# Strassen's scheme in the FFN up products, with block sums on GpSimd

### What is the reference?

```python
FFN_HIDDEN = 2816
def conv_ffn(h, w_up, conv_w, conv_b, w_down):
    up = h @ w_up                       # 512x1024 @ 1024x5632
    gate = causal_dwconv(up[..., :FFN_HIDDEN], conv_w, conv_b)
    val = up[..., FFN_HIDDEN:]
    return (jax.nn.silu(gate) * val) @ w_down

# per layer i:
f = conv_ffn(rms_norm(x, ffn_pre_g[i]), ffn_w_up[i], ffn_conv_w[i], ffn_conv_b[i], ffn_w_down[i])
x = x + rms_norm(f, ffn_post_g[i])
```

### What does the change do?

The first four pairs of each FFN stay as they were, save that the side tile is no longer scaled by the tokens' norm (the norm behind the FFN gets an equivalent epsilon). From the fifth pair on, 18 pairs in each layer, gate and side channels are taken as a 2x2 matrix of blocks: channels (gate, side) by halves of the inner size, against the inner halves by halves of the tokens (256 columns). Seven block products, in Winograd's form, replace eight; a block product is 4 blocks of the inner size by 3 matmuls of 256 columns, 84 matmuls for a pair. GpSimd makes four 128x512 sums of weight blocks per pair, and the product of side and silu. ScalarE and VectorE split 3.5 weight units for a pair in place of 2; ScalarE copies three block products out of PSUM, and VectorE adds five half tiles of 128x256. The split of the hidden tiles moves for the most part into the down product, and two more `w_raw` places are added. GpSimd also makes the sums of token blocks once in each layer, during the four plain pairs.

```diff
@@ the order of uses of the five weight slots @@
+    PLAIN = 4
+    FP = FT - PLAIN
+    FAST = [range(U_UP[layer] + 2 * PLAIN, U_DOWN[layer]) for layer in range(DEPTH)]
+    PRODUCTS = 7
+    READ = {"A11 A12": 2, "S3 S2": 4, "S4 A22": 6, "S1": 7}
...
@@ gpsimd @@
+            def weight_sums(layer, i):
+                n, u = FP * layer + i, FAST[layer].start + 2 * i
+                a11, a12 = raw(u)[:, 0:HALF_D], raw(u)[:, HALF_D:]
+                a21, a22 = raw(u + 1)[:, 0:HALF_D], raw(u + 1)[:, HALF_D:]
+                s1, s3, s2 = s_one[:, n % 2, :], s_two[:, 0, :], s_two[:, 1, :]
+                pool.wait_ge(raw_landed[RAW_PLACE[u + 1]], RAW_COUNT[u + 1])
+                if n >= 2:
+                    pool.wait_ge(s1_lo_done, n - 1)
+                pool.tensor_tensor(s1, a21, a22, ALU.add).then_inc(s_made, 1)
+                pool.wait_ge(raw_landed[RAW_PLACE[u]], RAW_COUNT[u])
+                if n >= 1:
+                    pool.wait_ge(ss_lo_done, n)
+                pool.tensor_tensor(s3, a11, a21, ALU.subtract).then_inc(s_made, 1)
+                pool.wait_ge(s_made, 4 * n + 1)
+                pool.tensor_tensor(s2, s1, a11, ALU.subtract).then_inc(s_made, 1)
+                pool.wait_ge(s_made, 4 * n + 3)
+                pool.tensor_tensor(a21, a12, s2, ALU.subtract).then_inc(s_made, 1)
+            def gate(layer, i):
+                n, t = FP * layer + i, PLAIN + i
+                pool.wait_ge(summed_up, SUMS * n + SUM_C22)
+                pool.wait_ge(act_done, FT * layer + t + 1)
+                pool.tensor_tensor(hid[:, t, :], side[:], acc[:], ALU.mult).then_inc(gated_done, 1)
...
+            for layer in range(DEPTH):
+                block_sums(layer)
+                weight_sums(layer, 0)
+                for i in range(FP):
+                    if i + 1 < FP:
+                        weight_sums(layer, i + 1)
+                    if i:
+                        gate(layer, i - 1)
+                gate(layer, FP - 1)
@@ scalar @@
+            def aa_high(layer, i):
+                n, u = FP * layer + i, FAST[layer].start + 2 * i
+                act.wait_ge(raw_landed[RAW_PLACE[u]], RAW_COUNT[u])
+                slot_free((n, "A11 A12"))
+                nc.scalar.activation(w_hi[slot((n, "A11 A12"))][:], raw(u), ACT.Copy).then_inc(aa_hi_done, 1)
...
+                for i in range(FP):
+                    n, t, more = FP * layer + i, PLAIN + i, i + 1 < FP
+                    if i == 0:
+                        t_high(layer, 3)
+                    act.wait_ge(prod_done, PRODUCTS * n + 1)
+                    if n:
+                        act.wait_ge(summed_up, SUMS * (n - 1) + SUM_C11)
+                    nc.scalar.copy(p1[:], bank[pair_bank(layer, i, AT_P1)][:, 0:HALF_T]).then_inc(copied, 1)
+                    if i:
+                        gate_conv(layer, t - 1)
+                    s1_high(layer, i)
+                    if more:
+                        aa_high(layer, i + 1)
+                    else:
+                        splits_to(U_DOWN[layer] + 1)
+                    act.wait_ge(prod_done, PRODUCTS * n + 3)
+                    if n:
+                        act.wait_ge(summed_up, SUMS * (n - 1) + SUM_C22)
+                    nc.scalar.copy(p7[:], bank[pair_bank(layer, i, AT_P7)][:, 0:HALF_T]).then_inc(copied, 1)
+                    if i:
+                        gate_silu(layer, t - 1)
+                    if more:
+                        ss_high(layer, i + 1)
+                    else:
+                        splits_to(U_DOWN[layer] + 2)
+                    act.wait_ge(prod_done, PRODUCTS * n + 4)
+                    nc.scalar.copy(p6[:], bank[pair_bank(layer, i, AT_P1)][:, 0:HALF_T]).then_inc(copied, 1)
+                    if more:
+                        sa_high(layer, i + 1)
+                    else:
+                        splits_to(U_DOWN[layer] + 3)
+                    if i >= FP - FIRST:
+                        hid_high(layer, i - FP + FIRST + 1)
...
@@ vector @@
+            def sa_low(layer, i):
+                n, u = FP * layer + i, FAST[layer].start + 2 * i
+                at = slot((n, "S4 A22"))
+                dve.wait_ge(sa_hi_done, n + 1)
+                nc.vector.tensor_tensor(w_lo[at][:], raw(u + 1), w_hi[at][:].bitcast(F32), ALU.subtract).then_inc(sa_lo_done, 1)
+            def s1_low(layer, i):
+                n = FP * layer + i
+                at, cols = slot((n, "S1")), slice(n % 2 * HALF_D, (n % 2 + 1) * HALF_D)
+                dve.wait_ge(s1_hi_done, n + 1)
+                nc.vector.tensor_tensor(w_lo[at][:, cols], s_one[:, n % 2, :], w_hi[at][:, cols].bitcast(F32),
+                                        ALU.subtract).then_inc(s1_lo_done, 1)
...
+            def last_sums(layer, i):
+                n = FP * layer + i
+                dve.wait_ge(copied, COPIES * n + COPY_P6)
+                dve.wait_ge(prod_done, PRODUCTS * (n + 1))
+                nc.vector.tensor_tensor(pu[:], p6[:], bank[pair_bank(layer, i, AT_P5)][:, 0:HALF_T], ALU.add).then_inc(summed_up, 1)
+                dve.wait_ge(summed_up, SUMS * n + SUM_U)
+                nc.vector.tensor_tensor(late, pu[:], bank[pair_bank(layer, i, AT_P3)][:, 0:HALF_T], ALU.add).then_inc(summed_up, 1)
+                dve.wait_ge(summed_up, SUMS * n + SUM_C12)
+                whole = cpad[:, CW - 1:CW - 1 + T]
+                nc.vector.tensor_tensor(whole, whole, r_row[:, 0, :], ALU.mult).then_inc(gate_in, 1)
+                nc.vector.tensor_tensor(side[:, HALF_T:], pu[:], p7[:], ALU.add).then_inc(summed_up, 1)
...
+                for i in range(FP):
+                    n, t, more = FP * layer + i, PLAIN + i, i + 1 < FP
+                    if i == 0:
+                        t_low(layer, 3)
+                    else:
+                        last_sums(layer, i - 1)
+                        gate_taps(layer, t - 1)
+                    s1_low(layer, i)
+                    dve.wait_ge(copied, COPIES * n + COPY_P1)
+                    dve.wait_ge(prod_done, PRODUCTS * n + 2)
+                    dve.wait_ge(tap_done, 2 * (HID0[2 * layer] + t))
+                    nc.vector.tensor_tensor(early, p1[:], bank[pair_bank(layer, i, AT_P2)][:, 0:HALF_T], ALU.add).then_inc(summed_up, 1)
+                    if more:
+                        aa_low(layer, i + 1)
+                        ss_low(layer, i + 1)
+                        sa_low(layer, i + 1)
+                    else:
+                        splits_to(U_DOWN[layer] + 3)
+                    if i >= FP - FIRST:
+                        hid_low(layer, i - FP + FIRST + 1)
+                    dve.wait_ge(copied, COPIES * n + COPY_P6)
+                    dve.wait_ge(prod_done, PRODUCTS * n + 6)
+                    dve.wait_ge(gated_done, HID0[2 * layer] + t)
+                    nc.vector.tensor_tensor(side[:, 0:HALF_T], p6[:], bank[pair_bank(layer, i, AT_P7)][:, 0:HALF_T],
+                                            ALU.add).then_inc(summed_up, 1)
+                last_sums(layer, FP - 1)
+                gate_taps(layer, FT - 1)
+                for k in range(3, FT):
+                    splits_to(U_DOWN[layer] + k + 1)
+                    hid_low(layer, k + 2)
@@ tensor @@
+            def block(layer, i, part, late, which, x_hi, x_lo, start, stop):
+                n = FP * layer + i
+                at = slot((n, part))
+                dst = bank[pair_bank(layer, i, which)][:, 0:HALF_T]
+                for k in range(KT // 2):
+                    cols = slice(late * HALF_D + k * P, late * HALF_D + (k + 1) * P)
+                    last = three(dst, w_hi[at][:, cols], w_lo[at][:, cols], x_hi[:, k, :], x_lo[:, k, :],
+                                 start and k == 0, stop and k == KT // 2 - 1, skip_group_check=not start)
+                last.then_inc(prod_done, 1)
...
+            def up_pair(layer, i):
+                n = FP * layer + i
+                t_hi, t_lo = ([t_part(hs, h, k) for k in range(4)] for hs, h in ((hs_hi, h_hi), (hs_lo, h_lo)))
+                pe.wait_ge(aa_lo_done, n + 1)
+                bank_free(layer, i, AT_P1)
+                block(layer, i, "A11 A12", 0, AT_P1, quarter(h_hi, 0, 0), quarter(h_lo, 0, 0), True, True)
+                bank_free(layer, i, AT_P2)
+                block(layer, i, "A11 A12", 1, AT_P2, quarter(h_hi, 1, 0), quarter(h_lo, 1, 0), True, True)
+                pe.wait_ge(ss_lo_done, n + 1)
+                if i == 0:
+                    pe.wait_ge(t_lo_done, 4 * layer + 2)
+                bank_free(layer, i, AT_P7)
+                block(layer, i, "S3 S2", 0, AT_P7, t_hi[0], t_lo[0], True, True)
+                pe.wait_ge(copied, COPIES * n + COPY_P1)
+                block(layer, i, "S3 S2", 1, AT_P1, t_hi[1], t_lo[1], False, True)
+                pe.wait_ge(sa_lo_done, n + 1)
+                bank_free(layer, i, AT_P3)
+                block(layer, i, "S4 A22", 0, AT_P3, quarter(h_hi, 1, 1), quarter(h_lo, 1, 1), True, True)
```

(183 more changed lines are left out.)

172 lines of the change are left out of this document (132 added, 40 removed).

### What did one profiled run look like?

The page is one execution under the profiler, slowest core; times in us unless marked ns, Lnnn a source line. Parts: engine busy times, 40 slices in busy tenths (PEclk is TensorE's granted clock), DMA queues, the critical chain, the costliest instruction groups (busy, mean ns, idle before and its releaser), DMA issues.

```text
span 1338.4 us, 15750 instructions
## 1 busy us (share of the span) xinstructions
PE 1327.8 (99%) x6382; PEld 1109.5 (83%) x6382; DVE 786.2 (59%) x1140; ACT 570.9 (43%) x875; POOL 28.1 (2%) x30
## 2 busy tenths in 40 slices
PE   8999999999999999999999999999999999999998
PEld 6888888888888888888888888888888888888886
DVE  5888888888526666556632265445566666564223
ACT  6766665556315533333331262223554333333112
POOL 1000000000000000000000000000000000000000
PEclk9999999999999999999999999999999999999999
DMA  5533233442331333333343313334233333334331
GB/s 155 158 110 110 80 97 109 125 121 69 128 108 48 95 107 98 95 95 95 95 137 115 95 32 112 102 102 126 63 88 102 95 97 101 102 96 126 97 109 63
DMA packets 181772, 135.68 MB, mean 101 GB/s; under 512 B 5645, under 2 KB 169893, under 8 KB 180677
## 3 DMA queue, kind: packets, MB, share of 16 engines
q1 hardware_dynamic: 181653, 134.62, 33.5%
q10 hardware_dynamic: 48, 0.07, 0.0%
HBM read 132.51 MB, written 2.16 MB: 101 GB/s over the span
## 4 chain that ended last, share of the span: by engine, by line
PE 98%; ACT 1%; DMA 1%; DVE 0%; issue 0%; SPq 0%; DVEq 0%; ACTq 0%
PE bank L863 22%; PE bank L864 22%; PE bank L865 22%; PE bank L926 9%; PE bank L928 9%; PE bank L927 9%; PE bank L1065 1%; PE bank L1075 1%; PE bank L903 1%; PE bank L1055 1%; DMA x_tok<-in_x 1%; PE bank L1048 1%; PE bank L1040 0%; PE bank L1043 0%; PE bank L1001 0%; ACT mask L423 0%
## 5 line engine op out<-in xcount | busy, mean ns | idle before, releaser
L863 PE MATMUL bank<-h_hi,w_hi 128*128 128x512 f32 (+1 forms) x1328 | 509.0, 383 | 0.0
L865 PE MATMUL bank<-h_lo,w_hi 128*128 128x512 f32 (+1 forms) x1328 | 506.7, 382 | 0.0
L864 PE MATMUL bank<-h_hi,w_lo 128*128 128x512 f32 (+1 forms) x1328 | 506.5, 381 | 0.0
L592 DVE TENSOR_TENSOR w_lo<-w_raw,w_hi 128x1024 fp32r<-128x1024 f32 x227 | 285.1, 1258 | 324.2 <-ACT w_hi L362 324.2
L362 ACT ACTIVATE w_hi<-w_raw 128x1024 fp32r<-128x1024 f32 x227 | 237.1, 1051 | 196.3 <-PE bank L928 172.5
L865 PEld LDWEIGHTS bank<-h_lo,w_hi 128*128 128x128 f32 x1328 | 249.5, 188 | 48.2
L863 PEld LDWEIGHTS bank<-h_hi,w_hi 128*128 128x128 f32 x1328 | 249.6, 188 | 48.0
L864 PEld LDWEIGHTS bank<-h_hi,w_lo 128*128 128x128 f32 x1328 | 249.7, 188 | 47.6
L926 PE MATMUL bank<-w_hi,hid_hi 128*128 128x512 f32 x416 | 162.4, 390 | 0.0
L928 PE MATMUL bank<-w_hi,hid_lo 128*128 128x512 f32 x416 | 161.9, 389 | 0.0
L927 PE MATMUL bank<-w_lo,hid_hi 128*128 128x512 f32 x416 | 161.8, 389 | 0.0
(11 more groups left out here) (145 smaller groups left out, 941.7 us busy)
## 6 DMA issues: line engine op xcount, KB each, us to landing
w_raw<-in_ffn_w_up SPq DMA_DIRECT2D x88, 512.0 KB, 3.8
w_raw<-in_ssd_w_in SPq DMA_DIRECT2D x48, 512.0 KB, 3.9
w_raw<-in_ffn_w_down SPq DMA_DIRECT2D x44, 512.0 KB, 3.5
w_raw<-in_sc_w_in SPq DMA_DIRECT2D x24, 512.0 KB, 3.7
acs_b<-acs_dram SPq DMA_DIRECT2D x8, 1024.0 KB, 6.2
w_raw<-in_ssd_w_out SPq DMA_DIRECT2D x16, 512.0 KB, 3.5
w_raw<-in_sc_w_out SPq DMA_DIRECT2D x8, 512.0 KB, 3.6
x_tok<-in_x SPq DMA_DIRECT2D x4, 512.0 KB, 5.4
```

Source lines behind the costliest of these rows:

```text
L592: nc.vector.tensor_tensor(w_lo[slot(u)][:], w_raw[:, u % 2, :], w_hi[slot(u)][:].bitcast(F32), ALU.subtract).then_inc(w_lo_done, 1)
L863: nc.tensor.matmul(dst, wh, xh, start=start, stop=False)
L864: nc.tensor.matmul(dst, wl, xh, start=False, stop=False)
L865: return nc.tensor.matmul(dst, wh, xl, start=False, stop=stop)
```

### How fast was the old version?

| what | before |
|---|---|
| time, median of 3 runs | 1339.38 us (1339.37 to 1340.46) |
| profiled execution, its own time | 1340.12 us |
| span of that execution | 1338.4 us |
| busy: PE, DVE, ACT, POOL | 1327.8, 786.2, 570.9, 28.1 us |
| the chain that ended last, by engine | PE 98%, ACT 1%, DMA 1% |
| DVE sum of two 128x512 tiles, one from PSUM (`cpad`) | 0.69 us |
| DVE sum of two 128x256 tiles, one from PSUM (`prev`) | 0.42 us |
| ScalarE 128x1024 (`w_hi`), 128x512 with scale and bias (`acc`), silu | 1.05, 0.82, 0.63 us |
| GpSimd sum of two 128x512 tiles in SBUF (`total`), mean of 16 | 1.45 us |

### What did the forecast say?

VectorE, slowed by GpSimd, was taken to bound each fast pair at about 12.5 us in place of TensorE's 10.8. 1.6 us over 36 pairs gave 58 us, the ends a few more: 1400 us, likely 1338 to 1442.

### Did it help?

New time over old: 1.0527, so slower.

The kernel with the change takes 1410.22 us (median of 4 runs, 1409.68 to 1410.46), the kernel before 1339.38 us: a ratio of 1.0527, with a 95% interval of 1.0508 to 1.0545. It is 70.8 us slower.

A forecast was written before the change was run, and what follows sets the result against it.

The forecast's parts named there:

- TensorE alone would need 10.1 us for a pair: Fast FFN pairs: 84 matmuls of 256 columns at 0.12 us, about 0.75 us less a pair, if TensorE stays the limit.
- VectorE's work alone fits, 8.6 us: Fast FFN pairs: low parts, taps, norm product and half sums take VectorE 8.6 us a pair, which fits without GpSimd's effect.
- VectorE runs at a third of its pace while GpSimd runs: Fast FFN pairs: VectorE loses some 0.55 us per GpSimd microsecond, 3 to 4 us a pair, a little less for PSUM reads.
- VectorE's waits for ScalarE add 0.3 us, and TensorE waits for the low parts of its weights: Fast FFN pairs: VectorE's 12.2 us become about 12.5 with waits for ScalarE; TensorE is held by its weights' low parts.
- Each pair is 1.6 us longer, 58 us over 36 pairs, and the ends of the two stretches add a few: Both FFN stretches: 36 pairs each 1.6 us longer, 58 us, plus a few us for filling and draining at the ends.
- The total of 1400 us: Whole kernel: predicted time 1400 us, likely between 1338 and 1442, with chance 0.79 of slower by over 0.2%.
- The strongest way to the other side: Fast FFN pairs: GpSimd mostly meets VectorE's pauses or slows it less; under 10.1 us, 1312 us; chance of faster 0.18.

### Why was the prediction right?

The forecast was 1400 us, slower, because of GpSimd's effect on VectorE; measured were 1410.22 us against 1339.38. The main cause is the one forecast: GpSimd's five operations for each pair of gate and side tiles and VectorE's operations on two SBUF tensors exclude each other in time. That takes 4.4 us of VectorE's time in a pair. With it VectorE needs 12.4 us for a pair, more than the 10.9 us that TensorE took before and the 10.08 us that it needs now. With GpSimd's operations cut to 16 columns from the third pair of a layer on, and every instruction, wait and copy kept, the kernel took 1332.83 us, a pair 10.08 us with TensorE always busy; with 384 columns, 1370.07 us and 11.02 us. Five such sums put into the kernel before, without any of Strassen's scheme, took it to 1403.65 us.

- *TensorE alone would need 10.1 us for a pair, since 256 columns step by 0.12 us.* Right: 10.08 us with GpSimd's operations cut to 16 columns. The new waits for copies out of PSUM and the change of bank every 12 matmuls cost nothing once VectorE is on time. An eighth fewer multiplications are 7% less time: 84 x 0.12 = 10.08 us against the 10.88 us of a pair before (the forecast had 10.8).
- *VectorE's work alone fits, 8.6 us.* Right, and a little less: 12.4 - 4.4 = 8.0 us, since in the trace an operation issued back to back starts some 0.08 us before the end of the one ahead.
- *VectorE runs at a third of its pace while GpSimd runs.* The size was good (3 to 4 us lost were forecast, 4.4 measured), the form was not: the pace was a mean over operations that stand still. An operation on two SBUF tensors waits for the GpSimd operation under way, 1.1 us each time; one that reads PSUM keeps its 0.41 us; and when VectorE is first, GpSimd waits (2.15 us in place of 1.3). The Trainium skill states this rule in "SBUF — State Buffer", section "Who interferes with whom": a VectorE instruction with two SBUF inputs contends with a GpSimd instruction that reads SBUF, the first to issue holds the shared pair of ports for the whole instruction and the other blocks, and a VectorE instruction with at most one SBUF input, outside the modes that use two ports, does not contend. The trace agrees on all three.
- *VectorE's waits for ScalarE add 0.3 us, and TensorE waits for the low parts of its weights.* Wrong in the steady state, where VectorE has no pause at all; it is ScalarE that waits for VectorE, 4.2 us in each pair. TensorE waited for the low parts only 5.2 us in the 190 us looked at, and 21.8 us for a copy by ScalarE; this wait goes back to VectorE too.
- *Each pair is 1.6 us longer, 58 us over 36 pairs, and the ends of the two stretches add a few.* The pair was forecast at 12.5 us and measured at 12.40 in the steady state, 1.52 us over the 10.88 of before. The 18 pairs of a layer took 221.35 us on TensorE, in place of 195.8: 25.5 us a layer, 51 in all and not 36 x 1.52 = 55, since the first two pairs and the last two are shorter (the last 10.26 us). The ends were the term that was put far too low: counted from the first matmuls of the FFN, the first pair on Strassen's scheme starts 8.7 us later than the same place in the kernel before, in both layers. A stop of TensorE at this entry, 6.3 us from one matmul to the next, is most of it, and three shorter pauses before it make about 2.5 us. Behind the stop 20 matmuls step by 0.21 us in place of 0.12, at a granted clock of 0.50, which costs about 1.9 us and is counted in the pairs. Twice 25.5 and twice 8.7 are 68 of the 70.8 us; the two down products are each 0.7 us longer.
- *Where the entry's loss comes from* was not forecast. Ahead of the stop VectorE makes three low parts of token sums before it takes up the last plain gate tile, and ScalarE's first weight split of the new kind stands behind that tile. GpSimd's first weight sums run beside them, and two taps and three low parts take some 3.8 us longer than without. With the sums moved to VectorE the stop was 2.5 us and not 6.3, in both layers: the larger part of this stop is GpSimd's blocking too. The order of operations at the entry leaves the rest; no run changed it.
- *The total of 1400 us* came out within 10 us partly by luck. In the pair's 12.5 us VectorE's own work was 0.6 too high, the blocking 0.8 too low (3.6 against 4.4) and the wait for ScalarE 0.3 too high; over the kernel, the pairs were 7 us too high (58 against 51) and the ends some 17 too low (3 against 20).
- *The strongest way to the other side, a pair under 10.1 us and 1312 us.* GpSimd would have had to miss VectorE. With its operations at 16 columns from the third pair on, 1332.83 us was reached, not 1312: the first pairs and the entry, where GpSimd still works at full width, take back some 10 us in a layer, with the same stop of 6.3 us.

With the five operations on VectorE in place of GpSimd the kernel took 1388.25 us: faster by 22 us than with GpSimd's help, slower than before, as VectorE, with one wait of 0.55 us for ScalarE, is still the limit at 11.75 us a pair. The Trainium skill warns of this in "Perfetto Trace Analysis", section "Optimizing Scalar/DVE Operations": as the two engines share an SBUF read port, moving work between them might not help. Here it hurt: 1.1 us taken from VectorE for an operation that VectorE does itself in 0.6 to 0.7 us. A split that leaves VectorE out was not tried.

### What carries over to other kernels?

Before work is given to GpSimd, add to VectorE's load about 1.1 us for each 128x512 float32 operation on SBUF that will meet VectorE's operations on two SBUF tensors, and compare that with what VectorE would need for it; an idle row in the profile is not free time. VectorE's operations that read PSUM, which kept their length here, are the ones to place beside GpSimd's; no run tried such an order. And when TensorE's work is cut by a scheme that needs more splits and sums, find first which engine is the limit with that added work: here 64% of VectorE became all of it. The first pairs of a new scheme need a look of their own: GpSimd's preparation for them blocked VectorE while TensorE waited.

### What was not expected of the hardware?

Blocking is by whole operations and in both directions, in an order that repeats from pair to pair: two low parts in a row were each held for 1.1 us by two GpSimd operations in a row, where GpSimd's second took 2.27 us. Even 16 columns of GpSimd work, 0.22 us when free, took 0.8 to 1.3 us when they met VectorE's operations, with almost nothing lost by VectorE.
